# Recurrence output as (gated scores x raw tokens) x value weights, attention values projected first, all orders planned anew

**Profile.** One profiled execution on the slowest core, in us unless ns is written; L12 is line 12 of the kernel. 1 busy time (PEld: TensorE's weight loads), 2 busy tenths in 40 slices (PEclk: granted clock), 3 DMA queues, 4 the chain that ended last, 5 costly groups with the idle time before them and its releaser, 6 DMA issues.

```text
span 196.8 us, 2887 instructions; the slowest of 8 cores (194.1 to 196.8 us)
## 1 busy us (share of the span) xinstructions
PE 172.0 (87%) x1032; PEld 145.3 (74%) x1032; DVE 137.8 (70%) x238; ACT 105.9 (54%) x164; POOL 44.5 (23%) x46
## 2 busy tenths in 40 slices
PE   0079998999699999995999999999999999998940
PEld 0047776777499889984999898798887887797730
DVE  0064363252989999989999959998559769278861
ACT  2087485839852535485792413079414966784351
POOL 4004108000020500040050293912370004001020
PEclk9999999999999999997599999999999999999996
DMA  6799999597960420559130322234500755576002
GB/s 158 241 297 245 231 364 309 171 320 273 257 210 2 129 84 3 201 170 342 39 107 0 110 108 47 87 104 139 202 14 3 245 182 213 169 189 180 0 0 53
DMA packets 10877, 30.50 MB, mean 155 GB/s; under 512 B 2208, under 2 KB 2784, under 8 KB 10864
## 3 DMA queue, kind: packets, MB, share of 16 engines
q1 hardware_dynamic: 10736, 30.06, 49.6%
q10 hardware_dynamic: 128, 0.27, 0.8%
HBM read 29.79 MB, written 0.26 MB: 153 GB/s over the span
## 4 chain that ended last, share of the span: by engine, by line
PE 60%; DMA 14%; DVE 9%; issue 5%; SPq 5%; ACT 3%; POOL 1%; POOLq 0%; DVEq 0%; ACTq 0%
PE psum L1164 12%; PE psum L1167 11%; PE psum L1170 11%; DMA x_t<-tokens 8%; DMA w_raw<-w_chunks 6%; PE psum L1212 6%; PE psum L1214 6%; SPq L528 5%; PE psum L1160 4%; DVE w_lo L513 3%; PE psum L1304 2%; PE psum L1290 2%; PE psum L1341 2%; PE psum L1259 2%; DVE small L920 1%
## 5 line engine op out<-in xcount | busy, mean ns | idle before, releaser
L513 DVE TENSOR_TENSOR w_lo<-w_raw,w_hi 128x1024 fp32r<-128x1024 f32 (+2 forms) x38 | 46.0, 1229 | 26.6 <-ACT w_hi L683 26.6
L683 ACT ACTIVATE w_hi<-w_raw 128x1024 fp32r<-128x1024 f32 (+2 forms) x46 | 46.1, 1026 | 17.3 <-DMA w_raw<-w_chunks 8.3
L1164 PE MATMUL psum<-hT_hi,w_hi 128*128 128x264 f32 (+1 forms) x136 | 41.0, 301 | 0.5 <-DVE f L901 0.5
L1170 PE MATMUL psum<-hT_hi,w_lo 128*128 128x264 f32 (+1 forms) x136 | 39.9, 293 | 0.6 <-DVE w_lo L513 0.6
L1167 PE MATMUL psum<-hT_lo,w_hi 128*128 128x264 f32 (+1 forms) x136 | 39.9, 293 | 0.0
L513 POOL TENSOR_TENSOR w_lo<-w_raw,w_hi 128x1024 fp32r<-128x1024 f32 x8 | 21.1, 2639 | 82.3 <-ACT w_hi L683 82.3
L1164 PE MATMUL psum<-w_hi,hT_hi 128*128 128x512 f32 (+1 forms) x64 | 26.6, 416 | 10.9 <-ACT w_hi L683 10.9
L1164 PEld LDWEIGHTS psum<-hT_hi,w_hi 128*128 128x128 f32 (+1 forms) x136 | 25.7, 189 | 2.8 <-DVE f L901 0.7
L1167 PEld LDWEIGHTS psum<-hT_lo,w_hi 128*128 128x128 f32 (+1 forms) x136 | 25.6, 189 | 1.6
L1170 PEld LDWEIGHTS psum<-hT_hi,w_lo 128*128 128x128 f32 (+1 forms) x136 | 25.5, 188 | 1.5 <-DVE w_lo L513 0.8
L1167 PE MATMUL psum<-w_lo,hT_hi 128*128 128x512 f32 (+1 forms) x64 | 26.3, 410 | 0.0
(11 more groups left out here) (187 smaller groups left out, 264.4 us busy)
## 6 DMA issues: line engine op xcount, KB each, us to landing
w_raw<-w_chunks SPq DMA_DIRECT2D x43, 512.0 KB, 5.5
xT<-tokens_t SPq DMA_DIRECT2D x8, 264.0 KB, 9.1
x_t<-tokens SPq DMA_DIRECT2D x3, 512.0 KB, 15.5
w_raw<-w_first SPq DMA_DIRECT2D x2, 256.0 KB, 5.1
x_t<-tokens SPq DMA_DIRECT2D x2, 256.0 KB, 11.7
...
```

Of the source, the lines that this page charges most:

```text
L513: return eng.tensor_tensor(low_part(c), raw(c), high_part(c).bitcast(F32), ALU.subtract)
L683: act.activation(high_part(c), raw(c), ACT.Copy).then_inc(whi.sem, 1)
L1164: pe.matmul(dst, a_hi, m_hi, start=first, stop=False)
L1170: return pe.matmul(dst, a_lo, m_hi, start=False, stop=last)
```

**Timings so far.**

- time, median of 3 runs: 201.08 us (200.67 to 202.04)
- span of the profiled execution, slowest core (its time outside the profiler is not recorded apart): 196.8 us (cores 194.1 to 196.8)
- TensorE busy: 172.0 us (87%), 1032 matmuls
- VectorE, ScalarE, GpSimd busy: 137.8, 105.9, 44.5 us
- HBM read: 29.79 MB
- TensorE idle before its first matmul: 10.9 us
- VectorE's low parts of weights, 38: 46.0 us, 1229 ns each
- GpSimd's low parts of weights, 8: 21.1 us, 2639 ns each

**Task.**

```python
h = rms_norm(tokens, mix_norm)               # T x 1024
proj = h @ w_in                              # hi = h @ w_hi: T x 512, 4 heads x 128
# sparse attention: top 128 keys of each query by the indexer, and the 16 meta tokens
o_attn = softmax(q k^T, picked keys) @ v     # v = av
# recurrence, per head: state and output
f = lower_bound + (1 - lower_bound) * sigmoid(hf)
S_t = diag(f_t) S_{t-1} + (1 - f_t) outer hi_t
o_t = S_t^T silu(hq_t)
mixed = [rms_norm(o_attn) * silu(ag), rms_norm(o) * silu(hg)]
y = rms_norm(tokens + mixed @ w_out, final_norm)
```

**Modification.** The value projection `hi` is no longer computed for every token. The decayed keys are multiplied by the decayed queries (`aT`) to give the gated scores of the earlier tokens, with the tokens' normalisation as scale; the scores times the raw tokens give `G` (one chunk of 128 model columns by 4 heads x 64 queries), and `G` times the weights of `hi` gives the output in one PSUM bank. `kdT`, `state`, `S` and `hout` on TensorE go. The raw tokens come in once more (`xk`, eight loads of 128x640 fp32 into two buffers), and `xk`, `aT` and `G` are split into high and low parts on ScalarE and VectorE. `av` is now the first group projected; its values are left without the tokens' normalisation, which goes into the transposed probabilities. All five plans are rewritten.

```diff
+CHUNK_KS["av"] = [range(0, 1), range(1, 2), range(2, 3), range(3, 4), range(4, 6), range(6, 8)]
+BY_TOKEN, BY_COLUMN, OWN_ONLY, OUT = ("av",), ("hf", "ak"), ("iq", "hq", "aq", "hg", "ag"), ("o0", "o1")
+BY_SUM = "hi"
...
 PE_PLAN = """
-hi 1 0, hi 3 0-1, hi 1 1, hi 0 0, hi 2 0, hi 0 1-3, hi 1 2, hi 2 1, hi 1 3-4, hi 3 2-3, hi 2 2, hi 0 4, hi 3 4
...
+av 1 0, av 0 0, av 2 0, av 3 0, av 1 1, av 0 1, av 1 2, av 0 2, av 2 1, av 1 3, av 0 3, av 2 2-3, av 3 1-3, av 0 4-5
...
+hf 1 0 0-3, qT iq, hf 1 0 4, hf 1 1 0-7, hf 1 0 5, index 0, index 1, hf 1 0 6-7, index 2, index 3, ak 3 0 0-6, hq 0-5
+ak 3 0 7, hq 6-7, ak 2 0 0-2, qT hq, ak 2 0 3-7, ak 3 1 0-1, aq 0, piece 0, aq 1, ak 3 1 2-6, aT 3, aT 1, ak 3 1 7
+ak 2 1 0, aq 2, piece 1, aT 2, piece 2, piece 3, aq 3, aT 0, piece 4, aq 4, piece 5, piece 6, aq 5, ak 2 1 1-2, aq 6-7
+ak 2 1 3-6, G 0, G 1, hi 0, qT aq, hi 1, ak 2 1 7, ak 0 0 0-3, ak 1 1 0, G 2, ak 0 0 4-6, ak 1 1 1, ak 0 0 7
+ak 1 1 2-4, G 3, hi 2, ak 1 0 0-1, G 4, hi 3, ak 1 1 5-7, hi 4, ak 0 1 0, G 5, ak 0 1 1-7, ak 1 0 2-7, hi 5, G 6, G 7
+score 3, hi 6-7, score 2, hg 0-7, score 1, qT hg, score 0, mixHT, ag 0-3, probT 0, probT 1, ag 4-5, probT_own, pv 1
+pv 0, probT 2, probT 3, ag 6-7, pv 2, pv 3, pv_own, qT ag, o0 0-2, asum, o0 3, o1 0, mixAT, o1 1-3, o0 4-7, o1 4-7
 """
...
 POOL_PLAN = """
-floor, lo iq 3, norm 4, ownT, norm 3, norm 0, norm 1, norm 2, ikrs, lo ak 1, lo ak 2, lo aq 1, lo av 1, kzero
-rotations, krope 0, lo av 2, krope 1, hnorm, lo av 3, krope 2, krope 3, lo ag 0, asum, final 0, final 1
+floor, norm 4, lo av 1, lo av 2, lo av 3, norm 3, lo av 4, lo av 5, lo hf 0, lo ikw 0, ownT, norm 0, lo hf 3, norm 1
+norm 2, lo iq 0, lo iq 2, lo iq 1, ikrs, lo ak 2, lo hq 1, lo iq 3, rotations, lo ak 0, lo hq 0, lo hq 3, lo hi 0
+lo aq 0, kzero, lo aq 2, lo aq 3, lo hg 0, lo hi 2, lo hi 3, krope 3, krope 2, lo hg 3, lo hg 2, lo hg 1, krope 1
+krope 0, lo o0 0, hnorm, lo ag 0, lo ag 2, lo o0 1, lo o0 2, lo o1 1, lo o1 0, asum, final 0, final 1
 """
...
+                elif kind == "xk":
+
+                    k = step[1]
+                    if k >= 2:
+                        tr.wait_full(sp, ("G", k - 2))
+                    load(xk[:, k % 2, :, :], tokens_k[k], s_xk[k % 2])
...
+                    act.activation(xk_hi[:, k % 2, :, :], xk[:, k % 2, :, :], ACT.Copy).then_inc(xk_high.sem, 1)
...
+                    act.activation(G_hi[:, k % 2, :], bank(tr, step)[:, 0:GH * OWN], ACT.Copy, scale=gain_x[:, k:k + 1])\
+                        .then_inc(G_high.sem, 1)
...
-                    act.activation(probT[0:r, at % 2, :], bank(tr, step)[0:r, :], ACT.Copy).then_inc(tr.freed(step), 1)
+                    act.activation(probT[0:r, at % 2, :], bank(tr, step)[0:r, :], ACT.Copy, scale=rs_x[0:r, i:i + 1])\
+                        .then_inc(tr.freed(step), 1)
...
+                elif kind == "aT":
+
+                    i = step[1]
+                    r = TILES[i][1]
+                    aT_high.wait(dve, i)
+                    dve.scalar_tensor_tensor(out=aT_lo[0:r, i, :], in0=bank(tr, step)[0:r, 0:GH * OWN], scalar=rs_x[0:r, i:i + 1],
+                                             in1=aT_hi[0:r, i, :].bitcast(F32), op0=ALU.mult, op1=ALU.subtract)\
+                        .then_inc(tr.freed(step), 1)
...
+                    dve.tensor_tensor(xk_lo[:, b, 0:OWNT, :], xk[:, b, 0:OWNT, :], xk_hi[:, b, 0:OWNT, :].bitcast(F32), ALU.subtract)
+                    dve.tensor_tensor(xk_hi[OWN:P, b, OWNT, :], xk[OWN:P, b, OWNT, :], xk_hi[OWN:P, b, OWNT, :].bitcast(F32),
+                                      ALU.subtract).then_inc(xk_done.sem, 1)
+                elif kind == "G":
+                    k = step[1]
+                    G_high.wait(dve, k)
+                    dve.scalar_tensor_tensor(out=G_lo[:, k % 2, :], in0=bank(tr, step)[:, 0:GH * OWN], scalar=gain_x[:, k:k + 1],
+                                             in1=G_hi[:, k % 2, :].bitcast(F32), op0=ALU.mult, op1=ALU.subtract)\
+                        .then_inc(tr.freed(step), 1)
...
+                elif g == BY_SUM:
+
+                    w_low()
+                    for j in range(2):
+                        a, cols = slice(j * P, (j + 1) * P), slice(2 * j * GK, 2 * (j + 1) * GK)
+                        a_hi, a_lo = G_hi[:, k % 2, a], G_lo[:, k % 2, a]
+                        pe.matmul(b[:, cols], a_hi, m_hi[:, cols], start=first and j == 0, stop=False, skip_group_check=True)
+                        pe.matmul(b[:, cols], a_lo, m_hi[:, cols], start=False, stop=False, skip_group_check=True)
+                        ins = pe.matmul(b[:, cols], a_hi, m_lo[:, cols], start=False, stop=last and j == 1,
+                                        skip_group_check=True)
...
-                    transposes(step, [kk[:, h, c0:c0 + r] for h in range(GH)])
...
+                    for h in range(GH):
+                        ins = pe.matmul(bank(tr, step)[0:r, h * OWN:(h + 1) * OWN], kk[:, h, c0:c0 + r], q_inf[:, h, :],
+                                        start=True, stop=True)
+                    ins.then_inc(tr.sem, 1)
+                elif kind == "G":
...
                     for i in range(OWNT):
                         r = TILES[i][1]
...
-                        ins = pe.matmul(bank(mi, ("state",))[:, c], k_end[0:r, i, c], hv[0:r, i, c], start=i == 0,
-                                        stop=i == OWNT - 1)
...
+                        three(dst, xk_hi[0:r, b, i, :], xk_lo[0:r, b, i, :], aT_hi[0:r, i, :], aT_lo[0:r, i, :], i == 0, False)
+                    pe.wait_ge(s_owndone, 1)
+                    pe.matmul(dst, xk_hi[:, b, OWNT, :], aT_hi[:, OWNT, :], start=False, stop=False)
+                    pe.matmul(dst, xk_hi[0:OWN, b, OWNT, :], aT_lo[0:OWN, OWNT, :], start=False, stop=True).then_inc(tr.sem, 1)
...
-                    for h in range(GH):
-                        c = slice(h * GK, (h + 1) * GK)
-                        pe.matmul(bank(mi, step)[0:OWN, c], A[:, h, :], hv[0:OWN, OWNT, c], start=True, stop=False)
-                        ins = pe.matmul(bank(mi, step)[0:OWN, c], q_inf[:, h, :], S[:, h, :], start=False, stop=True)
```

More of the change, by code:

```diff
@@ new lines @@
+av 1 4-5, av 2 4-5, av 3 4-5, av 0 6, av 1 6, av 2 6, av 3 6, av 0 7, av 1 7, av 2 7, av 4 0, hf 2 1 0-1, ikw 0-7
+hf 3 1 0-1, av 4 1-4, R 0, av 4 5-7, hf 2 1 2-6, hf 3 1 2-5, R 1, hf 3 1 6-7, hf 2 1 7, av 3 7, ikT, hf 0 1 0, iq 0-1
+hf 0 1 1-3, hf 0 0 0-7, iq 2-5, hf 0 1 4-7, hf 2 0 0-2, kiT, hf 2 0 3-5, hf 3 0 0-6, iq 6-7, hf 3 0 7, hf 2 0 6-7
+hf 1 0 0-3, qT iq, hf 1 0 4, hf 1 1 0-7, hf 1 0 5, index 0, index 1, hf 1 0 6-7, index 2, index 3, ak 3 0 0-6, hq 0-5
+ak 3 0 7, hq 6-7, ak 2 0 0-2, qT hq, ak 2 0 3-7, ak 3 1 0-1, aq 0, piece 0, aq 1, ak 3 1 2-6, aT 3, aT 1, ak 3 1 7
@@ L122 @@
 """
 ACT_PLAN = """
[L124 to L133, removed]
@@ L134 @@
-probT 3, high o0 2, high o0 1, attn, out ag, high o1 2, qT ag, mix 0, high o1 3, low 0, low 1, final 0, final 1
+high av 0, norm 4, hT 0, hT 1, high av 1, high av 2, hT 2, high av 3, hT 3, norm 3, hT 4, high av 4, hT 5, high av 5
+high hf 0, high ikw 0, hT 6, hT 7, out av 0, floor, out av 1, norm 0, high hf 3, out av 2, xk 0, norm 1, high hf 2
+high hf 1, xk 1, R 0, out av 4, norm 2, high iq 0, R 1, high iq 2, out av 3, ikT, high iq 1, high hq 1, high ak 2
+high ak 1, high iq 3, kiT, spread 0, out iq, high ak 3, spread 3, qT iq, spread 2, high ak 0, high hq 0, index 0
@@ new lines @@
+index 1, high hq 2, index 2, high hq 3, index 3, spread 1, summed, high hi 0, high aq 0, out hq, logs, qT hq
+out ak 3 0, high aq 1, qexp, high hi 1, high aq 2, decays, aT 3, aT 1, out ak 2 0, out ak 3 1, aT 2, high aq 3, aT 0
+high hg 0, aT_own, out aq, high hi 2, G 0, G 1, qT aq, xk 2, out ak 2 1, high hi 3, kswap 1, xk 3, G 2, out ak 0 0
+xk 4, G 3, ksplit 3, G 4, xk 5, high ag 3, out ak 1 1, ksplit 2, xk 6, G 5, high hg 3, out ak 0 1, high hg 2, xk 7
+out ak 1 0, kswap 0, G 6, high hg 1, G 7, high o0 0, biases, high ag 0, hout, score 3, ksplit 1, high ag 2, ksplit 0
@@ L135 @@
+high ag 1, score 2, out hg, high o0 1, score 1, qT hg, high o0 2, score 0, high o0 3, probT 0, probT 1, mix 1
+high o1 3, probT_own, high o1 2, probT 2, probT 3, out ag, high o1 1, high o1 0, qT ag, attn, mix 0, low 0, low 1
+final 0, final 1
 """
 DVE_PLAN = """
-lo hi 0, hT 0, hT 1, lo hi 1, lo hi 2, hT 2, hT 3, lo hi 3, hT 4, hT 5, lo hi 4, hT 6, hT 7, lo iq 2, lo ikw 0
-lo iq 1, own hi, lo iq 0, floor, lo hf 1, lo hf 2, lo hf 0, rope iq, lo hf 3, ikmul, lo hq 0, ikvar, qT iq, iktwo
-lo hq 2, mulf 0 1, kiT, lo hq 1, floor2, index 0, mulf 0 0, lo hq 3, lo ak 0, mulf 1 0, gate 0, mulf 1 1, index 1
@@ L140 @@
[L140 to L148, removed]
+lo av 0, hT 0, hT 1, hT 2, hT 3, hT 4, hT 5, hT 6, hT 7, floor, floor2, xk 0, lo hf 2, lo hf 1, xk 1, own av, ikmul
+mulf 3 1, mulf 2 1, ikvar, mulf 0 0, iktwo, lo ak 1, mulf 0 1, kiT, gate 0, mulf 3 0, rope iq, lo ak 3, mulf 2 0
@@ new lines @@
```

(153 more changed lines are left out.)

40 lines of the change are left out of this document (12 added, 28 removed).

**After the run.** The changed kernel takes 225.26 us (median of 4 runs, 223.36 to 227.23) against 201.56 us for the kernel before, a ratio of 1.12 (95% interval 1.113 to 1.127). The forecast was 187.5 us.

The account below looks back on a forecast made before the run. TensorE was taken to set the pace where the change acts: 201.1 - 13.5 = 187.6 us, with 2 us of VectorE waits against about 2 us won back. Predicted 187.5 us, range 183 to 195 us.

Parts of the forecast that it names:

- the sum: Whole kernel: 32.7 us of TensorE matmuls taken out, 19.2 us added, net 13.5 us less, 201.1 to 187.6 us.
- the one about VectorE: Between index and first scores: splitting adds some 10 us, GpSimd takes over about as much, same VectorE work in less time.
- 2 us of waits: Allowance for VectorE's tightness in the middle, set against about 2 us the new orders may win back.
- the way to the slower side: Middle stretch: busy GpSimd slows VectorE's products, 1.86 instead of 0.69 us for one; slower given a chance of 0.05.
- Half of its 36 us: Half the GpSimd slowdown: 15 products slowed by 1.2 us, as much again in chain waits; kernel near 204 us.
- its worst case: Full GpSimd slowdown of VectorE, from G to the scores: 187.6 + 36 = 224 us.
- The count of TensorE's work: Middle stretch, TensorE: 32.7 us of matmuls out, 19.2 us in at about 0.12 us each, net 13.5 us less.
- The start: Early work as long as before, with av instead of hi; the first load stays.
- The loads: Loads over the kernel: 2.6 MB more, claimed to have room.

**Why the prediction was wrong.**

The kernel became 24 us slower (225.3 us against 201.6 us) where 14 us faster was forecast (187.5 us).

**The main cause.** The new orders give GpSimd 34 of the subtractions that make the low parts of the weights (30 of them of 128x1024) with both operands in SBUF, instead of 8. While one of them runs, VectorE's operations that read two operands from SBUF don't proceed: in the chain that normalises the indexer's key, products of 0.42 us took 2.45 to 2.62 us beside subtractions of 2.46 us each, and TensorE waited 7.3 us for that chain. It holds the other way round too: a subtraction on GpSimd took 5.69 us instead of 2.4 us beside VectorE's. With the subtractions of GpSimd replaced by fills of the same tiles, which keep it busy for 100 us but read nothing, and with no order changed, the kernel took 193.4 us, 31.9 us less (on that chip the kernel before took 200.4 us; for the changed kernel it stands at 201.6 us), and the same products took 0.42 to 0.43 us. VectorE's same 241 instructions took 119.5 us instead of 155.1 us. TensorE's idle time was 25.3 us with the fills instead of 49.8 us, and its busy time 164.5 us instead of 175.3 us. The busy time goes with the granted clock, which stood more at its lower level, 1.2 GHz, around the waits: from 60 to 80 us TensorE was busy for 12.7 us at a mean of 0.83 of 2.4 GHz as changed, and for 19.7 us at 1.00 with the fills (0.907 and 0.971 over the span). The kernel before, with 26 more subtractions on GpSimd and none of the new computation, went from 201.6 to 213.9 us, and its products were stretched in the same way (0.43 to 2.46 us); how much of these 12.3 us is blocking and how much a lower clock of another origin is not shown.

The Trainium skill, page "SBUF — State Buffer", section "SBUF: two separate sides", has a rule for this: the port pair that VectorE and GpSimd share is an exclusive lock. A GpSimd operation takes it, and so does a VectorE operation in a two-port performance mode, or one with two SBUF inputs, this last only against a GpSimd operation that reads SBUF; whichever starts first has it for its whole instruction and the other waits. The traces agree for two SBUF inputs: products of 0.42 us took 2.45 to 2.62 us beside subtractions of 2.46 us, and 0.42 to 0.43 us beside fills, which don't read.

**What fell in the sum.** The step that failed is the one about VectorE: that GpSimd takes over about as much work as splitting adds, so that VectorE has the same work in a shorter stretch, with 2 us of waits. The balance of work was not even either: splitting adds about 14 us (by the run with 26 subtractions back on VectorE), not 10 us, and 25 subtractions x 1.22 us = 30 us went to GpSimd. But the price of moving them was put at nothing. Moving a subtraction to GpSimd freed 1.2 us of VectorE and put a 2.5 us operation on GpSimd, behind which VectorE's next operation on two SBUF operands could wait whole. VectorE's busy time rose by 17.3 us, from 137.8 to 155.1 us, where without the blocking it falls by 18 us (119.5 us with the fills).

**What was in sight.** The prediction named this very mechanism as the way to the slower side, from a product that took 1.86 us instead of 0.69 us beside GpSimd, and priced it at 204 to 224 us, but gave slower a chance of 5%. (Half of its 36 us on 187.6 us is 205.6 us, not 204.) The measured 225.3 us lie just above its worst case. The profile before had the sign twice, as GpSimd's own subtraction took 3.97 us once instead of 2.4 us while VectorE did one of its own. Going from 8 such subtractions to 34, with VectorE busy for 90% of the time from 70 to 140 us, makes such meetings frequent; the chance should have followed the count.

**What held.** The count of TensorE's work was right in its direction and 3.7 us too generous: the sum put the scores times the raw tokens, and their product with the weights, at 19.2 us, and in the trace with the fills one of eight such steps takes 2.86 us, so that eight take 22.9 us. Four matmuls of a step start 0.21 to 0.31 us after the one before them, not 0.12 us, at and next to a change of operands. By that estimate 9.8 us were to be had and not 13.5 us; with the fills TensorE's busy time was 7.5 us under the kernel before's and the time 7.0 us under it. The 2.3 us between 9.8 and 7.5 us are not accounted for. The start cost no more than before (first matmul after 9.4 us, 10.9 us before). The loads (32.4 MB read instead of 29.8 MB) held up no matmul directly; but with the fills TensorE waited 3.3 us at the scores, and the chain that ended last went there through a 7.0 us transfer of the keys for their rotation. Whether the added loads lengthened it is not shown.

**Whether the saving could be had.** With 26 subtractions back on VectorE the time was 213.4 us, and 210.6 us with them placed better. Most of VectorE's own lengths came back (the key's low part 0.70 us instead of 2.05 us), but 26 x 1.23 = 32 us of work came too, and TensorE waited once for 8.5 us in the one and for 8.1 us in the other. Before either wait some 5 us of VectorE's time were still delay beside GpSimd, which was doing its part of the keys' rotation and one of its 8 remaining subtractions. Neither place for the subtractions gave back what the smaller product saves; whether another order would, above all one with nothing on GpSimd beside the rotation, is not tried.
